# A gated scan in which TensorE instead of VectorE adds the first direction's output to the second's

## The chip, the core and the metric

The kernel runs on one core of a Trainium2 chip. The metric is the time of one execution in microseconds (us), on the device. The engines are called as in the profile: PE is TensorE (PEld its weight loads), DVE is VectorE, ACT is ScalarE, POOL is GpSimd, SP is SyncE. Each runs its own instructions in their order; semaphores make one wait for another.

## What is computed

The program is a two-layer hybrid block. The change lies in the first layer, in a gated linear attention (GLA) with 4 heads that scans 1280 tokens (256 of context, 1024 of latents) forward and, with other gates, backward; the two outputs are added:

```python
def step(s, inp):
    g = jnp.cumsum(gc, axis=2)
    ...
    o = jnp.einsum('bhij,bhjv->bhiv', att, vc) + jnp.einsum('bhik,bhkv->bhiv', qc * jnp.exp(g), s)
    s = s * jnp.exp(g_last[:, :, 0, :, None]) + jnp.einsum('bhjk,bhjv->bhkv', kc * jnp.exp(g_last - g), vc)
    return s, o
...
for d in range(2):
    f = (lambda t: t) if d == 0 else (lambda t: jnp.flip(t, axis=2))
    s_ctx = gla_final_state(f(kc), f(vc), f(lgc[d]))
    if ctx_out:
        oc = oc + f(gla_chunk_scan(f(qc), f(kc), f(vc), f(lgc[d]), zero))
    ol = ol + f(gla_chunk_scan(f(ql), f(kl), f(vl), f(lgl[d]), s_ctx))
```

## The kernel before

`gla_scan` is one stage between two barriers of all engines. The tokens are cut into 10 chunks of 128. `steps` walks 10 steps; in each, the forward direction takes one chunk and the backward direction another, coming from the other end. A step has 8 units `u`: direction `d = u // 4`, head `h = u % 4`. Step `s` and unit `u` are written (s,u) here.

Both directions write into one tile `o`. Who comes to a chunk first writes, who comes second adds. `steps` tells this by `fresh`: steps 0, 2, 3, 4 and 5 are fresh (first visits), steps 1, 6, 7, 8 and 9 are not (second visits): 40 units of each kind.

What a unit does, and where:

- PE, `decay`: sums of the log gates into PSUM, four products of 512 columns (L870), done two units ahead. ACT takes their exponential (L1008). DVE multiplies it into the queries (`query`, L1070), POOL into the keys (L843, three instructions).
- PE, `products` (L893 to L911): 48 small products, the scores. They wait for the queries and keys of their unit.
- DVE, `attention` (L1087): five masked copies pick the scores out of PSUM. The first waits for `tree_done`, that is for PE's `products`.
- PE, `turn` (L916): a transpose of the keys. It waits for the first of these five copies of its own unit. ACT copies it out (L1028).
- PE, `output` of the unit before: three products of 256 columns in float32, each run as two instructions: query times state (L922) and scores times values (L926), which accumulate in one PSUM region `O_PS`; keys times values (L929) into another.
- In a fresh step ACT copies `O_PS` to `o` (`keep_output`, L974). In a step that isn't fresh DVE adds it onto `o` (in `update`, L1098). Either raises `o_added`, for which the next unit's L922 waits.
- DVE, `update`: the new state (L1103), after L929.

PE's order within unit u is: `products(u)`, `decay(u+2)`, in units 2 and 6 the gate product of the next step (L861), `turn(u)`, `output(u-1)`. DVE's order is `attention(u)`, `query(u+2)`, `update(u-1)`, and in units 3 and 7 `gate_sum` (L1057), in units 4 and 0 `gate_low` (L1062). ACT's order is `fading(u)` (L967), `decay(u+2)`, the copy L1028, `keep_output(u-1)` in a fresh step, and then a part of the next step's gate: L982 in units 1 and 5, L988 in 2 and 6, L992 and L994 (the logarithm, for which `gate_sum` waits) in 3 and 7, L1000 in 4 and 0. Since `output(u-1)` stands in unit u, the last output of a step runs in the first unit of the next.

The order is written out by hand; no scheduler moves anything.

Of the kernel before, what the change touches and what calls it, by code (L numbers as in the profile page):

```python
# [26 lines left out]
ALU = mybir.AluOpType  # L27
# [7 lines left out]
NT = T // P  # L35
# [4 lines left out]
GH, GDK, GDV = 4, 128, 256  # L40
# [726 lines left out]
def gla_scan(c, qk, v, o, g1, gates, mask_d, w2_d, vr_d):  # L767
# [11 lines left out]
    nc, U = c.nc, 2 * GH  # L779
# [17 lines left out]
    E_PS, TREE_PS, DIAG_PS, O_PS, KS_PS, GATE_PS = 0, 2 * BANK, 4 * BANK, 5 * BANK, 6 * BANK, 7 * BANK  # L797
# [3 lines left out]
    def begins(s):  # L801
        return isinstance(s, int) and s == 0
# [24 lines left out]
    with c.stage() as block:  # L827
# [23 lines left out]
        def _(pe):  # L851
# [12 lines left out]
            def decay(s, u):  # L864
                d, h = divmod(u, GH)
                pe.wait_ge(lg_split, s * 2 + (d + 1))
                pe.wait_ge(e_set, s * U + u)
                for t in range(0, NBLK * P, BANK):
                    for n, a in enumerate((lg_hi, lg_lo)):
                        mm = pe.matmul(c.psf[:, E_PS + t:E_PS + t + BANK], a[:, d, h * P:(h + 1) * P],  # L870
                                       tree[:, d, t:t + BANK], start=(n == 0), stop=(n == 1))
                mm.then_inc(e_done, 1)
# [42 lines left out]
                pe.wait_ge(picked, s * (U * PICKS) + (u * PICKS + 1))  # L915
                pe.transpose(c.psf[:, TURN_PS:TURN_PS + P], kd[u % 2][:, (REST - LEVEL) * P:NKEY * P], c.ident[:, :]).then_inc(turned, 1)  # L916

            def output(s, u, chunk):
                d, h = divmod(u, GH)
                pe.wait_ge(o_added, s * U + (u + 1))  # L920
                pe.wait_ge(s_set, s * U + (u + U))
                pe.matmul(c.psf[:, O_PS:O_PS + GDV], qd[:, u % 4, CUM * P:(CUM + 1) * P], state[:, u, :],  # L922
                          start=True, stop=False)
                pe.wait_ge(picked, s * (U * PICKS) + (u + 1) * PICKS)
                vc = v[:, bass.ds(chunk[d], 1), h * GDV:(h + 1) * GDV]
                pe.matmul(c.psf[:, O_PS:O_PS + GDV], att[:, d, u % 2, :], vc, start=False,  # L926
                          stop=True).then_inc(o_done, 1)
                pe.wait_ge(kt_set, s * U + (u + 1))
                pe.matmul(c.psf[:, KS_PS:KS_PS + GDV], kt[:, u % 2, :], vc, start=True,  # L929
                          stop=True).then_inc(ks_done, 1)  # L930
# [4 lines left out]
            def body(pe, s, chunk, nxt, prev, fresh, prev_fresh):  # L935
                for u in range(U):
                    products(s, u, chunk)
                    if begins(s) and u == 1:
                        pe.wait_ge(v_first, 16)
                    if isinstance(s, int) and s == 2 and u == 1:  # L940
                        pe.wait_ge(v_rest, 16)
                    if u + 2 < U:
                        decay(s, u + 2)
                    elif nxt:
                        decay(s + 1, u + 2 - U)
                    if nxt and u in (2, 6):
                        if begins(s) and u == 2:
                            pe.wait_ge(w2_in, 16)
                        gate(s + 1, u // 4)
                    turn(s, u)  # L950
                    if u:
                        output(s, u - 1, chunk)
                    elif prev:
                        output(s + (-1), U - 1, prev)
            steps(pe, body, unrolled=True)
            output(NT - 1, U - 1, (NT - 1, 2))

        @block.scalar
        def _(act):
# [59 lines left out]
            def body(act, s, chunk, nxt, prev, fresh, prev_fresh):  # L1019
                for u in range(U):  # L1020
                    fading(s, u)
                    if u + 2 < U:
                        decay(s, u + 2)
                    elif nxt:
                        decay(s + 1, u + 2 - U)
                    act.wait_ge(turned, s * U + (u + 3))
                    act.wait_ge(ks_done, s * U + (u + 1))
                    act.activation(kt[:, u % 2, :], c.psf[:, TURN_PS:TURN_PS + P], ACT.Copy  # L1028
                                   ).then_inc(kt_set, 1)
                    if u and fresh:  # L1030
                        keep_output(s, u - 1, chunk)
                    elif not u and prev_fresh:
                        keep_output(s + (-1), U - 1, prev)
                    if nxt and u in (1, 5):
                        gate_input(s + 1, u // 4, nxt)
                    if nxt and u in (2, 6):
                        gate_size(s + 1, u // 4)
                    if nxt and u in (3, 7):
                        gate_log(s + 1, u // 4)
                    if nxt and u == 4:  # L1040
                        gate_high(s + 1, 0)
                    if prev and u == 0:
                        gate_high(s, 1)
            steps(act, body)

        @block.vector
        def _(dve):
# [41 lines left out]
                        c.psf[:, source:source + P])  # L1089
                    mm.then_inc(picked, 1)  # L1090

            def update(s, u, chunk, fresh):
                d, h = divmod(u, GH)
                if not fresh:
                    oc = o[:, bass.ds(chunk[d], 1), h * GDV:(h + 1) * GDV]
                    dve.wait_ge(o_done, s * U + (u + 3))
                    dve.wait_ge(o_added, s * U + 1)
                    dve.tensor_tensor(oc, c.psf[:, O_PS:O_PS + GDV].unsqueeze(1), oc, ALU.add  # L1098
                                      ).then_inc(o_added, 1)
                dve.wait_ge(ks_done, s * U + (u + 3))  # L1100
                dve.wait_ge(s_set, s * U + U)
                dve.wait_ge(fade_set, s * U + (u + 1))
                dve.scalar_tensor_tensor(state[:, u, :], state[:, u, :], fade[:, u % 4:u % 4 + 1],  # L1103
                                         c.psf[:, KS_PS:KS_PS + GDV], ALU.mult, ALU.add
                                         ).then_inc(s_set, 1)
# [6 lines left out]
            def body(dve, s, chunk, nxt, prev, fresh, prev_fresh):  # L1112
                for u in range(U):
                    attention(s, u)
                    if u + 2 < U:
                        query(s, u + 2, chunk)
                    elif nxt:
                        query(s + 1, u + 2 - U, nxt)
                    if u:
                        update(s, u - 1, chunk, fresh)  # L1120
                    elif prev:
                        update(s + (-1), U - 1, prev, prev_fresh)
                    if nxt and u in (3, 7):
                        gate_sum(s + 1, u // 4)
                    if nxt and u == 4:
                        gate_low(s + 1, 0)
                    if prev and u == 0:
                        gate_low(s, 1)
            steps(dve, body, unrolled=True)
            update(NT - 1, U - 1, (NT - 1, 2), False)  # L1130


def gla_finish(c, block, o, y_hi, y_lo, gnorm_d, vr_d):
# [1818 lines left out]
```

## Time and profile before

| | us |
|---|---|
| median of 3 runs (3330.34 to 3335.03) | 3333.17 |
| profiled execution, whole | 3332.93 |
| profiled execution, span of its instructions | 3331.2 |
| the scan's stage in it, from about 443 to 772 | 329 |
| one fresh step in it (from 585.51 to 617.75) | 32.24 |
| one step that isn't fresh (from 682.50 to 715.40) | 32.90 |

The span is 1.7 us shorter than the profiled execution. A step is measured here from the start of the transpose L916 in its unit 1 to that of the next step, so that it holds all of its outputs but none of the step before.

### The profile page before, as it was taken

The page shows a single profiled execution, that of the slowest core. Times are in us where ns is not written, and L with a number is a line of the kernel's source. Part 1 is how long each engine was busy: PE and PEld are TensorE (multiplying, and loading weights), DVE is VectorE, ACT ScalarE, POOL GpSimd, SP SyncE. Part 2 cuts the span into 40 slices and gives each one's busy share as a digit, 9 for nine tenths or more (in the row PEclk, how much of TensorE's full clock was granted, in tenths as well). Part 3 has the DMA queues.
Part 4 walks back from the last instruction along what each step waited for, and adds up shares of the span by engine and source line. Part 5 has one row for each costly group of instructions (what it writes and reads, how often), then busy time and mean ns, then how long its engine had stood idle before and what let it go on. Part 6 is the DMA issues. An engine that isn't in the chain of part 4 may idle for free. (4 is left out here: it accounts for less than half of the span.)

```text
span 3331.2 us, 56737 instructions
## 1 busy us (share of the span) xinstructions
PE 3022.0 (91%) x20258; PEld 2602.3 (78%) x20258; DVE 2027.3 (61%) x2829; ACT 1350.6 (41%) x2244; POOL 1530.6 (46%) x1161
## 2 busy tenths in 40 slices
PE   4999989996959999999998869999998799999999
PEld 3889966665849999999998647777777577778777
DVE  8987158898375555555464346666664565555555
ACT  3011155544144444444333335544442255445433
POOL 1322157772225555554764122212121267676787
PEclk8999999998969999999999879999999999999999
DMA  4557320003312232237332100000002122233734
GB/s 195 202 191 269 109 87 2 2 2 108 126 34 75 90 103 75 91 102 282 108 88 76 72 10 6 6 6 6 6 14 100 59 73 95 94 108 110 290 88 126
DMA packets 111704, 306.97 MB, mean 92 GB/s; under 512 B 12944, under 2 KB 26256, under 8 KB 108176
## 3 DMA queue, kind: packets, MB, share of 16 engines
q1 hardware_dynamic: 92208, 263.92, 23.6%
q10 hardware_dynamic: 19296, 40.26, 3.4%
q8 instruction: 140, 2.29, 0.3%
q14 instruction: 60, 0.49, 0.0%
HBM read 230.41 MB, written 73.73 MB: 91 GB/s over the span
## 5 line engine op out<-in xcount | busy, mean ns | idle before, releaser
L1625 PE MATMUL ps<-x_hi,w_hi 128*128 128x512 f32 (+3 forms) x1848 | 562.8, 343 | 62.6 <-DVE x_lo L1893 41.2
L1625 PE MATMUL ps<-x_hi,w_lo 128*128 128x512 f32 (+3 forms) x1848 | 554.9, 339 | 0.0
L1625 PEld LDWEIGHTS ps<-x_hi,w_hi 128*128 128x128 f32 x1848 | 333.2, 191 | 110.0 <-issue 50.8
L1625 PEld LDWEIGHTS ps<-x_hi,w_lo 128*128 128x128 f32 x1848 | 334.3, 191 | 25.0
L1508 POOL TENSOR_TENSOR w_lo<-up_raw,w_hi 128x512 fp32r<-128x512 f32 x176 | 235.9, 1345 | 220.5 <-ACT w_hi L1715 220.4
L2006 DVE TENSOR_TENSOR d_lo<-d_raw,d_hi 128x640 fp32r<-128x640 f32 (+1 forms) x154 | 205.4, 1341 | 213.3 <-ACT d_hi L1800 213.3
L1625 PE MATMUL ps<-x_low,w_hi 128*128 128x512 f32 (+3 forms) x1056 | 327.2, 337 | 0.0
L843 POOL TENSOR_TENSOR k_decayed<-decay,qk 128x256 f32<-128x256 f32 (+1 forms) x240 | 254.4, 1086 | 119.1 <-ACT decay L1008 95.7
L1544 POOL TENSOR_TENSOR dw_lo<-dn_a,dw_hi 128x512 fp32r<-128x512 f32 x154 | 218.1, 1418 | 158.9 <-ACT dw_hi L1797 158.7
L1642 PE MATMUL ps<-d_hi,dw_hi 128*128 128x320 f32 (+1 forms) x924 | 265.3, 342 | 21.9 <-DVE d_lo L2006 7.4
L1508 POOL TENSOR_TENSOR w_lo<-w_sum,w_hi 128x512 fp32r<-128x512 f32 x132 | 174.4, 1321 | 213.4 <-ACT w_hi L1715 213.4
L1642 PE MATMUL ps<-d_hi,dw_lo 128*128 128x320 f32 (+1 forms) x924 | 262.1, 338 | 0.0
L1642 PE MATMUL ps<-d_lo,dw_hi 128*128 128x320 f32 (+1 forms) x924 | 262.0, 338 | 0.0
L131 DVE CUSTOM_DVE_ANT_0 ps<-adaw_ring,cond,adab 128x1024 f32<-128x1024 f32 x128 | 203.9, 1593 | 55.0 <-DMA adaw_ring<-in_adaw 44.0
L1625 PE MATMUL ps<-x_lo,w_hi 128*128 128x320 f32 (+3 forms) x792 | 228.0, 343 | 0.0
L1797 ACT ACTIVATE dw_hi<-dn_a 128x512 fp32r (+1 forms) x154 | 97.1, 631 | 274.2 <-PE ps L1642 254.1
L1625 PEld LDWEIGHTS ps<-x_low,w_hi 128*128 128x128 f32 x1056 | 195.6, 190 | 13.2
L1966 DVE SCALAR_TENSOR_TENSOR conv<-ps,conv_w,conv 128x1023 f32<-128x1023 f32 (+1 forms) x132 | 130.1, 1013 | 122.1 <-ACT conv L1722 122.1
L1642 PEld LDWEIGHTS ps<-d_hi,dw_hi 128*128 128x128 f32 x924 | 162.2, 190 | 44.2 <-issue 18.5
L2729 DVE TENSOR_TENSOR pt_lo<-ps,pt_hi 128x512 fp32r<-128x512 f32 (+1 forms) x192 | 114.6, 597 | 129.8 <-ACT pt_hi L2627 129.3
L395 POOL TENSOR_SCALAR w_hi<-w_raw 128x1024 fp32r<-128x1024 f32 x26 | 32.4, 1247 | 339.2 <-PE ps L407 213.1
L672 PE MATMUL ps<-wvr_hi,h_hi 128*128 128x256 f32 x640 | 182.7, 285 | 4.5 <-ACTq L701 4.5
(290 smaller groups left out, 7999.3 us busy)
## 6 DMA issues: line engine op xcount, KB each, us to landing
up_raw<-in_up SPq DMA_DIRECT2D x88, 512.0 KB, 4.2
adaw_ring<-in_adaw SPq DMA_DIRECT2D x80, 512.0 KB, 4.2
d_raw<-blocks SPq DMA_DIRECT2D x77, 320.0 KB, 3.0
d_raw<-blocks SPq DMA_DIRECT2D x77, 256.0 KB, 2.7
dn_a<-in_dn SPq DMA_DIRECT2D x16, 1024.0 KB, 7.3
blocks<-t SPq DMA_DIRECT2D x44, 320.0 KB, 4.5
blocks<-t SPq DMA_DIRECT2D x44, 256.0 KB, 4.1
vr<-vr_out ACTq DMA_DIRECT2D x80, 128.0 KB, 2.5
```

Source lines behind the costliest of these rows:

```text
L131: return dve.tensor_tensor_reduce(junk, w, self.cond[:, j, :], 1.0, self.bias[:, n:n + 1], ALU.mult, ALU.add, self.c.mod[:, n, j:j + 1])
L395: pool.tensor_scalar(w_hi[:, s, :, :], raw[:, s, :, :], 1.0, 1.0, ALU.mult, ALU.mult).then_inc(hi_set, 1)
L672: mm = pe.matmul(c.ps[:, u % RING, 0:W], a[:, k, t * P:(t + 1) * P], b[:, s, k, :], start=(k == 0 and a is h_hi and b is w_hi), stop=(k == ...
L843: pool.tensor_tensor(kd[u % 2][:, lo * P:hi * P].rearrange("p (b t) -> p b t", t=P), e[:, u % 2, (LEVEL + lo) * P:(LEVEL + hi) * P].rearra ...
L1508: pool.tensor_tensor(w_lo[ring][:, :, :], source, w_hi[ring][:, :, :].bitcast(F32), ALU.subtract).then_inc(w_split, 1)
L1544: pool.tensor_tensor(dw_lo[w][:, :], part(sources[q], k), dw_hi[w][:, :].bitcast(F32), ALU.subtract).then_inc(dw_split, 1)
L1625: mm = pe.matmul(c.psf[:, place[pos] + at:place[pos] + at + m], a[:, k, :], b[:, k, at:at + m], start=(k == 0 and a is w_hi[ring] and b is ...
L1642: mm = pe.matmul(c.psf[:, home(q, m) + at:home(q, m) + at + size], a[:, m * P:(m + 1) * P], b[:, at:at + size], start=(at_first and q not ...
L1797: act.activation(dw_hi[w][:, :], sources[q][:, bass.ds(k * BANK, BANK)], ACT.Copy).then_inc(dw_hi_set, 1)
L1966: dve.scalar_tensor_tensor(y[:, half, a + 1:b], u(half)[:, a:b - 1], cw[:, bass.ds(f * 8 + half * 4, 1)], y[:, half, a + 1:b], ALU.mult, A ...
L2006: dve.tensor_tensor(d_lo[ring][:, :], d_raw[ring][:, :], d_hi[ring][:, :].bitcast(F32), ALU.subtract).then_inc(d_split, 1)
L2729: dve.tensor_tensor(pt_lo[:, k0:k0 + w, at], c.psf[:, T_PS[n]:T_PS[n] + w * P].rearrange("p (k t) -> p k t", t=P), pt_hi[:, k0:k0 + w, at] ...
```

## The change

In a step that isn't fresh PE now adds the first direction's output itself: between L922 and the scores' product, `output` multiplies the identity by the chunk of `o` that the first visit left, and accumulates into the same PSUM region. ACT then copies the sum out in every step, with `keep_output`, and DVE's add and its two waits go.

```diff
-            def output(s, u, chunk):
+            def output(s, u, chunk, fresh):
                 d, h = divmod(u, GH)
                 pe.wait_ge(o_added, s * U + (u + 1))
                 pe.wait_ge(s_set, s * U + (u + U))
                 pe.matmul(c.psf[:, O_PS:O_PS + GDV], qd[:, u % 4, CUM * P:(CUM + 1) * P], state[:, u, :],
                           start=True, stop=False)
+                head = slice(h * GDV, (h + 1) * GDV)
+                vc = v[:, bass.ds(chunk[d], 1), head]
+                if not fresh:
+                    pe.matmul(c.psf[:, O_PS:O_PS + GDV], c.ident[:, :], o[:, bass.ds(chunk[d], 1), head],
+                              start=False, stop=False)
                 pe.wait_ge(picked, s * (U * PICKS) + (u + 1) * PICKS)
-                vc = v[:, bass.ds(chunk[d], 1), h * GDV:(h + 1) * GDV]
                 pe.matmul(c.psf[:, O_PS:O_PS + GDV], att[:, d, u % 2, :], vc, start=False,
                           stop=True).then_inc(o_done, 1)
...
-                    if u and fresh:
+                    if u:
                         keep_output(s, u - 1, chunk)
-                    elif not u and prev_fresh:
+                    elif prev:
                         keep_output(s + (-1), U - 1, prev)
...
             steps(act, body)
+            keep_output(NT - 1, U - 1, (NT - 1, 2))
...
-            def update(s, u, chunk, fresh):
-                d, h = divmod(u, GH)
-                if not fresh:
-                    oc = o[:, bass.ds(chunk[d], 1), h * GDV:(h + 1) * GDV]
-                    dve.wait_ge(o_done, s * U + (u + 3))
-                    dve.wait_ge(o_added, s * U + 1)
-                    dve.tensor_tensor(oc, c.psf[:, O_PS:O_PS + GDV].unsqueeze(1), oc, ALU.add
-                                      ).then_inc(o_added, 1)
+            def update(s, u):
                 dve.wait_ge(ks_done, s * U + (u + 3))
```

PE, at the outputs of a step that isn't fresh, before (-) and now (+); the names are tiles, their numbers are buffers:

```order
 L916 MATMUL ps<-ident_58,k_decayed_144_3108 128x128
 L922 MATMUL ps<-state_3100,q_decayed_3106 128x256
-L926 MATMUL ps<-v_3097,att_3104 128x256
-L929 MATMUL ps<-v_3097,k_turned_3105 128x256
+L927 MATMUL ps<-o_3098,ident_58 128x256
+L930 MATMUL ps<-v_3097,att_3104 128x256
+L933 MATMUL ps<-v_3097,k_turned_3105 128x256
 L902 MATMUL ps<-q_decayed_3106,k_decayed_143_3107 64x65
 L902 MATMUL ps<-q_decayed_3106,k_decayed_143_3107 32x32
```

One product of 128 by 256 stands newly between the transpose and the next unit's scores.

ACT, around unit 3 of a step that isn't fresh, before:

```order
L988 ACTIVATE gate_log_3103<-ps 128x512
L966 REGISTER_ALU
L967 ACTIVATE fade_3109<-decay_3101 128x1
L1007 REGISTER_ALU
L1008 ACTIVATE decay_3101<-ps 128x1024
L1028 ACTIVATE k_turned_3105<-ps 128x128
L992 ACTIVATE gate_log_3103<-gate_log_3103 128x512
L994 ACTIVATE gate_log_3103<-gate_log_3103 128x512
```

and now, with other line numbers for the same work:

```order
L971 ACTIVATE fade_3109<-decay_3101 128x1
...
L1012 ACTIVATE decay_3101<-ps 128x1024
L1032 ACTIVATE k_turned_3105<-ps 128x128
L978 ISA
L978 ACTIVATE o_3098<-ps 128x256
L996 ACTIVATE gate_log_3103<-gate_log_3103 128x512
L998 ACTIVATE gate_log_3103<-gate_log_3103 128x512
```

The copy of `o` stands newly ahead of the gate's exponential and logarithm.

DVE, around units 3 and 4 of a step that isn't fresh, before:

```order
L1087 COPY_PREDICATED att_3104<-mask_3099,ps 128x128 x5
L1070 TENSOR_TENSOR q_decayed_3106<-decay_3101,qk_53 128x896
L1098 TENSOR_TENSOR o_3098<-ps,o_3098 128x256
L1103 SCALAR_TENSOR_TENSOR state_3100<-state_3100,fade_3109,ps 128x256
L1057 SCALAR_TENSOR_TENSOR ps<-ps,gate_log_3103 128x512
L1087 COPY_PREDICATED att_3104<-mask_3099,ps 128x128 x5
```

and now:

```order
L1092 COPY_PREDICATED att_3104<-mask_3099,ps 128x128 x5
L1075 TENSOR_TENSOR q_decayed_3106<-decay_3101,qk_53 128x896
L1101 SCALAR_TENSOR_TENSOR state_3100<-state_3100,fade_3109,ps 128x256
L1062 SCALAR_TENSOR_TENSOR ps<-ps,gate_log_3103 128x512
L1092 COPY_PREDICATED att_3104<-mask_3099,ps 128x128 x5
```

The add onto `o` is gone from between the query and the state.

## Rows read from the trace of the kernel before

**Rows 1.** The page's first part: busy time, share of the span, instructions, by engine.

```profile
PE 3022.0 (91%) x20258; PEld 2602.3 (78%) x20258; DVE 2027.3 (61%) x2829; ACT 1350.6 (41%) x2244; POOL 1530.6 (46%) x1161
```

**Rows 2.** Windows, a fresh step and another: length, PE, PEld, DVE, ACT, POOL, clock, DMA.

```profile
585.51:617.75 32.24, 30.43 (x477) 21.26 (x477) 27.90 (x61) 18.21 (x43) 25.33 (x25) 1.00 0.01 2
682.50:715.40 32.90, 30.44 (x477) 21.26 (x477) 29.79 (x69) 15.47 (x35) 25.45 (x24) 1.00 0.01 2
```

**Rows 3.** Timeline of PE: start, duration, transpose of unit 1, [idle before <-releaser].

```profile
488.68 0.33 PE L916 MATMUL ps<-ident,k_decayed 128*128 128x128 f32 x1 [0.46 <-DVE att L1087]
...
521.24 0.33 PE L916 MATMUL ps<-ident,k_decayed 128*128 128x128 f32 x1 [0.69 <-DVE att L1087]
...
649.79 0.33 PE L916 MATMUL ps<-ident,k_decayed 128*128 128x128 f32 x1 [0.41 <-DVE att L1087]
...
682.50 0.33 PE L916 MATMUL ps<-ident,k_decayed 128*128 128x128 f32 x1 [0.85 <-DVE att L1087]
...
715.40 0.33 PE L916 MATMUL ps<-ident,k_decayed 128*128 128x128 f32 x1 [0.87 <-DVE att L1087]
...
748.10 0.33 PE L916 MATMUL ps<-ident,k_decayed 128*128 128x128 f32 x1 [0.68 <-DVE att L1087]
```

**Rows 4.** Timeline of PE, the transposes of a fresh step, units 1 to 5.

```profile
585.51 0.33 PE L916 MATMUL ps<-ident,k_decayed 128*128 128x128 f32 x1 [0.61 <-DVE att L1087]
...
590.12 0.33 PE L916 MATMUL ps<-ident,k_decayed 128*128 128x128 f32 x1
...
593.58 0.27 PE L916 MATMUL ps<-ident,k_decayed 128*128 128x128 f32 x1
...
597.50 0.33 PE L916 MATMUL ps<-ident,k_decayed 128*128 128x128 f32 x1 [0.38 <-DVE att L1087]
...
601.63 0.33 PE L916 MATMUL ps<-ident,k_decayed 128*128 128x128 f32 x1 [0.54 <-DVE att L1087]
...
617.75 0.33 PE L916 MATMUL ps<-ident,k_decayed 128*128 128x128 f32 x1 [0.64 <-DVE att L1087]
```

**Rows 5.** Timeline of PE, the three products of one output.

```profile
593.69 0.60 PE L922 MATMUL ps<-state,q_decayed 128*128 128x256 f32 x2
...
594.13 0.59 PE L926 MATMUL ps<-v,att 128*128 128x256 f32 x2
...
594.56 0.59 PE L929 MATMUL ps<-v,k_turned 128*128 128x256 f32 x2
```

**Rows 6.** Timeline of ACT and DVE behind that output, in unit 3.

```profile
594.94 0.39 ACT L974 ACTIVATE o<-ps 128x256 f32 x1
...
595.20 0.64 ACT L992 ACTIVATE gate_log<-gate_log 128x512 f32<-128x512 f32 x1
...
595.88 0.63 ACT L994 ACTIVATE gate_log<-gate_log 128x512 f32<-128x512 f32 x1
...
596.54 0.70 DVE L1057 SCALAR_TENSOR_TENSOR ps<-ps,gate_log 128x512 f32<-128x512 f32 x1
...
597.15 0.97 DVE L1087 COPY_PREDICATED att<-mask,ps 128x128 f32<-128x128 int32 x3
```

**Rows 7.** Windows, four units of the last step.

```profile
749.66:763.27 13.61, 13.61 (x238) 10.30 (x237) 12.99 (x33) 5.12 (x12) 12.26 (x12) 1.00 0.01 4
```

**Rows 8.** Timeline of PE and DVE at the stage's end.

```profile
765.08 0.33 PE L916 MATMUL ps<-ident,k_decayed 128*128 128x128 f32 x1 [0.91 <-DVE att L1087]
...
768.03 0.33 PE L916 MATMUL ps<-ident,k_decayed 128*128 128x128 f32 x1 [0.48 <-DVE att L1087]
...
769.71 0.48 DVE L1103 SCALAR_TENSOR_TENSOR state<-state,fade,ps 128x256 f32<-128x256 f32 x1
...
770.33 0.67 PE L922 MATMUL ps<-state,q_decayed 128*128 128x256 f32 x2 [0.67 <-DVE state L1103]
...
771.91 0.48 DVE L1103 SCALAR_TENSOR_TENSOR state<-state,fade,ps 128x256 f32<-128x256 f32 x1
```

**Rows 9.** Instructions that write or read the tile `o`: duration ns min/median/max.

```profile
L1098 DVE TENSOR_TENSOR o<-ps,o x40: 410/417/425, 491.2 to 771.5; 128x256 f32<-128x256 f32 x40
```

More of the change, by code:

```diff
@@ L951, in body @@
                     if u:
-                        output(s, u - 1, chunk)
+                        output(s, u - 1, chunk, fresh)
                     elif prev:
-                        output(s + (-1), U - 1, prev)
+                        output(s + (-1), U - 1, prev, prev_fresh)
             steps(pe, body, unrolled=True)
-            output(NT - 1, U - 1, (NT - 1, 2))
+            output(NT - 1, U - 1, (NT - 1, 2), False)
         @block.scalar
@@ L1119, in body @@
                     if u:
-                        update(s, u - 1, chunk, fresh)
+                        update(s, u - 1)
                     elif prev:
-                        update(s + (-1), U - 1, prev, prev_fresh)
+                        update(s + (-1), U - 1)
                     if nxt and u in (3, 7):
@@ L1129, in _ @@
             steps(dve, body, unrolled=True)
-            update(NT - 1, U - 1, (NT - 1, 2), False)
+            update(NT - 1, U - 1)
 def gla_finish(c, block, o, y_hi, y_lo, gnorm_d, vr_d):
```

## The prediction

> **What bounds the kernel now.** I read the page's busy times first. PE is busy for 91% of the span and DVE for 61% [rows 1], but these are means over stages of different kinds, and the change touches one stage of 329 us alone. So I went to that stage, cut it into its ten steps by the transposes of unit 1 [rows 3, 4], and asked for the busy times of one fresh step and of one that isn't [rows 2]. These two are an experiment that the kernel before makes by itself. They hold the same work, except that in the fresh one ACT copies the output out, and in the other DVE adds it. The fresh step takes 32.24 us with DVE busy for 27.90, the other 32.90 with DVE busy for 29.79. PE is busy for 30.43 and 30.44 us. The changed kernel's second visits are fresh steps plus the identity products, so the fresh step is the base on which I build.
>
> Then I read the timeline of the fresh step, transpose by transpose [rows 4]. The reader is to see which transposes have an idle time in brackets. From 585.51 to 590.12 (4.61 us, with the gate's product in it) and on to 593.58 (3.46 us) there is none: PE ran without a gap, and what made the interval is PE itself. Before 597.50 and 601.63 PE sat idle for 0.38 and 0.54 us until DVE had picked the first scores: these intervals (3.92 and 4.13 us) are made by DVE, or by what DVE waited for. The second half of the step repeats this, with 0.64 us at its end at 617.75. So four intervals of eight belong to PE, and the other four to a loop through DVE in which PE has well under a microsecond to spare. Over a whole step PE is idle for 32.24 - 30.43 = 1.81 us, in the other kind of step for 2.46 us [rows 2]. That is the room for new work on PE, per eight units.
>
> **The change part by part.** *The identity product on PE, 40 times.* It has the shape and type of the products beside it, 128 by 256 in float32 as two instructions. Each of these shows 0.59 or 0.60 us, but they are pipelined, and what counts is the distance between starts: 593.69, 594.13, 594.56 [rows 5], that is 0.44 and 0.43. I take 0.435 us. Eight make 3.48 us per step. That is more than the 2.46 us in which PE is idle there, so the product can't hide in PE's waits, whatever DVE does.
>
> *DVE's add, 40 times, goes.* It took 0.417 us each [rows 9], 16.7 us in all. What it is worth on the path is read from the two kinds of step: 32.90 - 32.24 = 0.66 us for eight of them, since the intervals made by PE don't care.
>
> *ACT's copy in all steps.* It takes 0.39 us [rows 6], and ACT is busy for 15.47 of 32.90 us [rows 2], so the work itself costs nothing. Its wait does: it stands in ACT's order ahead of the next step's gate, and waits for the scores' product, which the identity product makes late. In unit 3 the path is: scores' product ends at 594.13 + 0.59 = 594.72 [rows 5], copy at 594.94, exponential at 595.20, logarithm from 595.88 to 596.51, DVE's gate sum from 596.54, DVE's first pick at 597.15 [rows 6], PE's transpose at 597.50 [rows 4]. With the identity product the scores' product ends at 595.16. The copy can't start before that, so it and all behind it come at least 0.22 us later (595.16 - 594.94), and at most 0.435. I take 0.35 here, since the copy began 0.22 us after its product and some of that is the semaphore's way; in unit 7, where the same path runs, I take the whole 0.435. In units 1, 2, 5 and 6 the interval is PE's own, and grows by 0.435. In units 0 and 4 the interval is DVE's, which starts 0.35 or 0.435 late but gets no longer; PE takes its product out of the 0.54 and 0.64 us in which it waited.
>
> So a second visit becomes 32.24 + 4 x 0.435 + 0.35 + 0.435 = 34.77 us. Against that stand the steps of before, from unit 1 to unit 1 [rows 3]: step 1, 521.24 - 488.68 = 32.56; step 6, 32.71; step 7, 32.90; step 8, 32.70. The losses are 2.21, 2.06, 1.87 and 2.07 us, together 8.21.
>
> *The last step* has no gate work, and PE runs through: four of its units show PE busy for 13.61 of 13.61 us [rows 7]. Units 1 to 4 grow by 0.435 each, 1.74. Before 765.08 PE waits 0.91 us for DVE, which hides the product of unit 5. From 765.08 to 768.03 scores, picks and transpose wait for each other in a ring through PE [rows 8]: 0.435. At the end the state at 769.71 starts when the third product ends, so it comes 0.435 later, the last output behind it too, and its own product is 0.435 longer: 0.87. DVE's add there lay beside that wait and gives nothing back; ACT's last copy (0.39) runs beside the last state (0.48) and is hidden by it. Sum 1.74 + 0.435 + 0.87 = 3.05.
>
> The stage gets 8.21 + 3.05 = 11.26 us longer. Behind it stands a barrier of all engines, so nothing later takes it back. The profiled execution took 3332.93 us, 0.24 below the median of the runs: 3332.93 + 11.26 = 3344.2 us.
>
> *Both ends of the cost.* From below: PE never waits. A half step of PE alone is 4.61 + 3 x 3.46 = 14.99 us [rows 4], a step 29.98, with eight products 33.46. Losses: 0.90, 0.75, 0.56 and 0.76, and 3.05 in the last step, together 6.02. From above: DVE's relief is worth nothing, and all 40 products lie on the path: 17.4 us. I take 11.26 because DVE's half of the loop is measured without its add, in the fresh steps. A gain below the lower end is excluded in the last step, where PE has no idle time, and elsewhere as far as the 2.46 us hold.
>
> **The rivals.**
>
> *DVE is the bound.* In the steps that aren't fresh DVE is busy for 29.79 of 32.90 us, 91%, while PE's weight loads fill 21.26, 65% [rows 2]. If every add lay on the path and the identity products fell into waits, 40 x 0.417 = 16.7 us would go: 3316.2 us. It decides if DVE sits in the ring in all eight units. For it speaks that PE waits for DVE's picks in half of the intervals; against it that the fresh step, which has no add, is only 0.66 us shorter, not 3.3. The Trainium skill, "Perfetto Trace Analysis", section "Identifying the Most-Contended Engine", says to judge TensorE by LDWEIGHTS busy % and not by matmul busy time, and to optimize the engine with the highest occupancy first; by it DVE is that engine and 3316.2 us would follow, where the rows give 3344.2. The intervals without a gap on PE speak against it here. 4%.
>
> *The product hides in PE's waits.* Then second visits take a fresh step's 32.24 us, -0.32, -0.47, -0.66 and -0.46, and the last step is unchanged: 3331.0 us, no change that can be told. Against it stand 3.48 us of work for 2.46 us of room. 5%.
>
> *PE becomes the only bound.* DVE's relief takes away its waits as well, and the lower end holds: 3332.93 + 6.02 = 3338.9 us. For it: DVE gets lighter in just these units. Against it: in the fresh steps it is as light, and PE waits all the same. 14%.
>
> *ACT's order gates everything.* The copy's wait pushes the gate's logarithm and high part, and through them DVE, in units 0 and 4 too; then each of 40 units pays 0.435 on top of before: 3332.93 + 17.4 = 3350.3 us. It decides if the gate's high part reaches DVE later than DVE's state. 12%.
>
> **How the numbers follow.** A measurement of this kernel tells some 0.2% (6.7 us) from no change. My forecast has 62%, and the 3% left over go to things in later stages that I don't see, a gain or a loss of some microseconds. Slower by over 0.2% (above 3339.8 us): the forecast, ACT's order and what of the rest falls there, 0.77. Within 0.2%: the hidden product, most of PE as the only bound, 0.19. Faster: 0.04. The range reaches from just below the lower end, 3338, to the upper end, 3350.3, with the runs' scatter of 2 us left out there since the case itself has only 12%; it leaves out the first two rivals and half of the last.
>
> **What would show it.** In the changed profile a second visit, from unit 1 to unit 1, should take about 34.8 us (33.5: PE alone; 32.2: hidden; 36.4: all on the path). The identity product should start 0.44 us behind L922, and the scores' product 0.43 behind it. In the last step the units without a wait should be 0.435 us longer. The transposes should still wait for DVE in two units of each half step, by 0.2 to 0.4 us, and the gate sum should follow ACT's logarithm at once. Fresh steps should keep their 32.2 us. I am wrong in kind if DVE's waits vanish and the step falls below 33.46 us, and wrong in size if the distance between the products isn't 0.435.

## The result: slower by 0.17%, a loss in the scan and a gain in a later stage

| | before | after |
|---|---|---|
| median of 20 runs each, us | 3332.99 | 3339.62 |
| lowest to highest | 3328.51 to 3338.21 | 3333.96 to 3348.65 |
| profiled execution | 3332.93 | 3340.01 |

The ratio is 1.0017, with an interval of 1.0010 to 1.0023: 6.6 us more, where 11.2 had been forecast. The time lies in the range, 4.6 us below the forecast. The two profiled executions, cut at the barriers of all engines, show that this is no small error in one place:

| stage | before, us | after, us | difference |
|---|---|---|---|
| the scan | 331.1 | 343.9 | +12.8 |
| the attention of the second layer | 637.8 | 628.3 | -9.5 |
| the last feed-forward block | 696.0 | 699.9 | +3.9 |
| the six others together | 1665.5 | 1665.3 | -0.2 |

The change touches no line of the attention. So there are two questions: is the scan's loss the one that was worked out, and what made a stage that starts 1.1 ms later 9.5 us shorter?

The page of after, its span, its busy line and the queue that carries instructions:

```profile
span 3338.2 us, 56875 instructions
...
PE 3039.0 (91%) x20338; PEld 2615.7 (78%) x20338; DVE 2022.2 (61%) x2789; ACT 1364.5 (41%) x2284; POOL 1525.4 (46%) x1161
...
q8 instruction: 123, 2.02, 0.2%
```

Against [rows 1] PE has 80 product instructions more (40 identity products of two each) and DVE and ACT have exchanged 40. The windows of after, a second visit and a fresh step, with the columns of [rows 2]:

```profile
688.33:723.16 34.83, 33.88 (x493) 24.30 (x493) 28.65 (x61) 18.35 (x43) 25.31 (x25) 1.00 0.01 2
608.76:641.00 32.24, 30.43 (x477) 21.26 (x476) 27.86 (x61) 18.19 (x42) 25.33 (x25) 1.00 0.01 2
```

The fresh step is as it was. In the second visit PE is busy for 33.88 of 34.83 us, 3.44 more than before, and idle for 0.95. Its transposes, units 1 to 7 and 0 and the next unit 1, answer to [rows 4]:

```profile
688.33 0.33 PE L916 MATMUL ps<-ident,k_decayed 128*128 128x128 f32 x1 [0.27 <-DVE att L1092]
693.40 0.33 PE L916 MATMUL ps<-ident,k_decayed 128*128 128x128 f32 x1
697.29 0.27 PE L916 MATMUL ps<-ident,k_decayed 128*128 128x128 f32 x1
701.54 0.33 PE L916 MATMUL ps<-ident,k_decayed 128*128 128x128 f32 x1 [0.29 <-DVE att L1092]
705.76 0.33 PE L916 MATMUL ps<-ident,k_decayed 128*128 128x128 f32 x1 [0.20 <-DVE att L1092]
710.78 0.33 PE L916 MATMUL ps<-ident,k_decayed 128*128 128x128 f32 x1
714.64 0.27 PE L916 MATMUL ps<-ident,k_decayed 128*128 128x128 f32 x1
718.89 0.33 PE L916 MATMUL ps<-ident,k_decayed 128*128 128x128 f32 x1 [0.26 <-DVE att L1092]
723.15 0.33 PE L916 MATMUL ps<-ident,k_decayed 128*128 128x128 f32 x1 [0.20 <-DVE att L1092]
```

In the first half the intervals are 5.07, 3.89, 4.25 and 4.22 us, where a fresh step has 4.61, 3.46, 3.92 and 4.13. The first two, with no wait at their end, grew by 0.46 and 0.43, the third by 0.33, the fourth by 0.09. In the second half they are 5.02, 3.86, 4.25 and 4.26, where the fresh step has 4.58, 3.43, 3.84 and 4.27: 0.44, 0.43, 0.41 and nothing. These are PE's four products of an output in after, start by start:

```profile
697.40 0.59 PE L922 MATMUL ps<-state,q_decayed 128*128 128x256 f32 x2
697.83 0.59 PE L927 MATMUL ps<-o,ident 128*128 128x256 f32 x2
698.26 0.59 PE L930 MATMUL ps<-v,att 128*128 128x256 f32 x2
698.69 0.59 PE L933 MATMUL ps<-v,k_turned 128*128 128x256 f32 x2
```

And ACT and DVE behind them, in unit 3, against [rows 6]:

```profile
698.98 0.38 ACT L978 ACTIVATE o<-ps 128x256 f32 x1 [0.23 <-PE ps L930]
699.26 0.62 ACT L996 ACTIVATE gate_log<-gate_log 128x512 f32<-128x512 f32 x1
699.92 0.63 ACT L998 ACTIVATE gate_log<-gate_log 128x512 f32<-128x512 f32 x1
...
700.58 0.70 DVE L1062 SCALAR_TENSOR_TENSOR ps<-ps,gate_log 128x512 f32<-128x512 f32 x1 [0.48 <-ACT gate_log L998]
701.19 0.97 DVE L1092 COPY_PREDICATED att<-mask,ps 128x128 f32<-128x128 int32 x3
```

The identity product starts 0.43 us behind L922 and the scores' product 0.43 behind that. ACT waits for it, and DVE's gate sum waits 0.48 us for ACT's logarithm and starts 0.03 after its end. The path in the prediction is there, link by link.

Five lengths serve for the comparisons below: steps 1, 6, 7 and 8, each from the transpose of its unit 1 to that of the next, and the last step to the end of its last state. They hold all 40 second visits. The rest of the scan is fresh steps (32.0 to 32.3 us in every kernel) and its first step, whose length changes between profiles (46.8 to 49.3 us from the barrier to the transpose of unit 1 of step 1) with no order by kernel.

| kernel | step 1 | 6 | 7 | 8 | last | sum | attention |
|---|---|---|---|---|---|---|---|
| before | 32.56 | 32.70 | 32.90 | 32.70 | 24.29 | 155.15 | 637.8 |
| after | 34.45 | 34.61 | 34.82 | 34.59 | 27.26 | 165.72 | 628.3 |
| before_again | 32.56 | 32.70 | 32.90 | 32.73 | 24.30 | 155.20 | 638.1 |
| after_again | 34.50 | 34.64 | 34.83 | 34.64 | 27.27 | 165.88 | 634.3 |
| copy_only | 31.86 | 32.09 | 32.23 | 32.02 | 24.06 | 152.26 | 637.9 |
| before_pe_pad | 32.55 | 32.73 | 32.88 | 32.67 | 24.31 | 155.14 | 637.3 |
| before_pad148 | 32.54 | 32.76 | 32.90 | 32.73 | 24.31 | 155.24 | 628.3 |
| after_pad96 | 34.46 | 34.62 | 34.80 | 34.64 | 27.25 | 165.77 | 637.9 |
| after_pad244 | 34.46 | 34.62 | 34.82 | 34.65 | 27.25 | 165.81 | 628.2 |
| product_twice | 37.34 | 37.30 | 37.41 | 37.52 | 30.67 | 180.24 | 637.9 |
| product_and_add | 34.28 | 34.29 | 33.55 | 33.56 | 27.23 | 162.92 | 628.2 |
| copy_late | 33.04 | 33.03 | 33.00 | 32.98 | 27.19 | 159.24 | 633.8 |
| mixed_pad | 31.88 | 32.06 | 32.23 | 32.03 | 25.17 | 153.38 | 628.4 |
| mixed8_pad | 31.88 | 32.12 | 32.22 | 32.04 | 25.22 | 153.47 | 630.5 |

### The profile page after: what moved, and what is told of

Same layout as the page of the kernel before. It is cut to its first block and busy times, and to the rows that moved or that the text cites. A ratio compares the mean times of both kernels' runs of the same rounds, so it can differ in the third digit from the quotient of the medians.

```text
span 3338.2 us, 56875 instructions
## 1 busy us (share of the span) xinstructions
PE 3039.0 (91%) x20338; PEld 2615.7 (78%) x20338; DVE 2022.2 (61%) x2789; ACT 1364.5 (41%) x2284; POOL 1525.4 (46%) x1161
```

## The experiments

### Is the scan's loss the product, the copy, or both?

**The two kernels again.** No edit; the runs tell what repeats.

> The kernel before, unchanged, profiled a second time. It tells what of the difference between the two profiles is scatter. The scan's ten steps should repeat: second visits of 32.56, 32.71, 32.90 and 32.70 us. The stage of the attention behind it took 637.8 us in the first profile of before and 628.3 in that of the changed kernel, with two loop rounds that begin 4.13 us late in the former. Theory A (where PE's instructions lie decides it): again 637.8 +- 1 with both late rounds. Theory B (scatter from execution to execution): another number of late rounds, anything from 628 to 640.

> The changed kernel, unchanged, profiled a second time and timed against before. Scan: second visits of 34.45, 34.60, 34.83 and 34.58 us again. Attention's stage: theory A (place of the instructions) 628.3 +- 1 and no late loop round; theory B (scatter) another value. Time against before: +5 to +8 us.

before_again took 3335.62 us (one time), after_again 3340.6 (ratio 1.0026, 1.0016 to 1.0036). The sum of second visits repeats within 0.2 us. In before the attention does too, with both late rounds (637.8 and 638.1 us), as theory A of the expectations said. In after it does not: 628.3 and 634.3 us for the same kernel, where theory A said 628.3 again.

**copy_only**: the change without its product.

```diff
-                if not fresh:
-                    pe.matmul(c.psf[:, O_PS:O_PS + GDV], c.ident[:, :], o[:, bass.ds(chunk[d], 1), head],
-                              start=False, stop=False)
```

> As the changed kernel, but without the identity product: ACT copies every output, and a second visit overwrites the first instead of adding (that addition is left out). It shows what DVE's relief is worth alone. My forecast's base: second visits fall to a fresh step's 32.24 us, the stage gets 1.9 us shorter than before. Rival (DVE is the bound): 0.417 us for each of 40 adds, 16.7 us shorter. PE's program is that of before, so theory A gives before's attention stage, 637.8 us with two late rounds; theory B gives any value from 628 to 640.

The median is 3332.3 us, ratio 0.9998 (0.9989 to 1.0007). Without DVE's 40 adds and with 40 copies more on ACT, the second visits become fresh steps, and the sum falls by 2.9 us, where 1.9 was expected. That is all that DVE's 16.7 us of adds were worth, so DVE is not the bound. The attention takes 637.9 us, as theory A said.

**product_twice**: the identity product in `for _ in range(2)`.

> The changed kernel with the identity product made twice in second visits (the first direction's output is then counted twice). PE as the pace: 0.435 us more for each unit less what PE still waits for DVE in it (0.2 to 0.29 us in four units of eight), so second visits of 37.0 to 38.1 us and 3.0 us more in the last step. If the product hid beside other work, they would keep 34.6 us.

3361.2 us (one time). The sum of second visits rises by another 14.5 us, 0.36 for each of 40 products: one more product is paid almost in full. The steps lie in the expected range; the last step grows by 3.4 us, where 3.0 was expected. The whole is 21 us above the profiled execution of after: the attention adds 9.6, on which more below, and the other stages together are some 3 shorter.

**product_and_add**: before, with the product on PE as well; DVE adds as before and ACT copies no second visit.

```diff
+                if not fresh:
+                    pe.matmul(c.psf[:, O_PS:O_PS + GDV], c.ident[:, :], o[:, bass.ds(chunk[d], 1), head],
+                              start=False, stop=False)
```

> The kernel before with the identity product put in and DVE's add left in place (the first direction's output is then counted twice). It shows what DVE's relief is worth beside the product. If DVE's relief matters as in the prediction, second visits take longer than the changed kernel's 34.6 us, by the 0.5 to 0.7 us which the add costs there in before, or more, since DVE's half of the ring is then late as well: 35.1 to 36.4 us. If PE is the only bound, they keep 34.6.

This missed: 35.1 us or more was expected for a second visit, and 34.28 came in steps 1 and 6 and 33.55 in steps 7 and 8. It holds PE's new products and all of DVE's old work, and is shorter than after. DVE's load can't be what makes a second visit 34.8 us long. What it lacks is ACT's copy ahead of the gate work.

**copy_late**: the whole change, but in second visits ACT does its part of the gate first and copies `o` out behind it.

```diff
-                    if u:
+                    if u and fresh:
                         keep_output(s, u - 1, chunk)
-                    elif prev:
+                    elif not u and prev_fresh:
                         keep_output(s + (-1), U - 1, prev)
...
+                    if u and not fresh:
+                        keep_output(s, u - 1, chunk)
+                    elif not u and prev and not prev_fresh:
+                        keep_output(s + (-1), U - 1, prev)
```

> The changed kernel with ACT's copy in second visits put behind the next step's gate work in ACT's order instead of ahead of it. By the prediction's term for ACT's order (0.35 in unit 3, 0.435 in unit 7) the gate's logarithm no longer waits for the identity product: units 3 and 7 fall from 4.25 and 4.26 us to PE's own pace of 3.86 to 4.0, second visits from 34.82 to about 34.2 us (step 7). Rival (a query on DVE that meets POOL's multiplications takes 1.8 instead of 1.1 us, and sets the ring's length): units 3 and 7 get shorter, but units 4 and 0 move with them, by up to 0.35 us either way: 33.5 us if the queries of units 3, 4, 7 and 0 come clear of POOL, as they did in product_and_add, 34.8 if they don't and lose elsewhere what units 3 and 7 gain.

The sum is 159.24 us: 4.1 above before instead of 10.6. The second visits take 33.0 us, where the prediction's term gave 34.2 and the rival 33.5 or 34.8: both missed. A window of copy_late, the eight units of a second visit, and one of product_and_add:

```profile
688.41:721.41 33.00, 33.00 (x494) 24.55 (x493) 26.18 (x60) 17.96 (x43) 25.22 (x24) 1.00 0.01 2
```

```profile
682.24:715.79 33.55, 33.50 (x493) 24.33 (x493) 28.66 (x69) 15.21 (x34) 25.38 (x25) 1.00 0.01 2
```

In copy_late PE is busy for 33.00 of 33.00 us: it is now the only bound. Its transposes of units 1 to 5 in step 7 show where the time went:

```profile
683.41 0.27 PE L916 MATMUL ps<-ident,k_decayed 128*128 128x128 f32 x1
688.41 0.33 PE L916 MATMUL ps<-ident,k_decayed 128*128 128x128 f32 x1
692.32 0.27 PE L916 MATMUL ps<-ident,k_decayed 128*128 128x128 f32 x1
696.13 0.27 PE L916 MATMUL ps<-ident,k_decayed 128*128 128x128 f32 x1
699.93 0.27 PE L916 MATMUL ps<-ident,k_decayed 128*128 128x128 f32 x1
```

No transpose waits any more. The first two intervals are nearly as in after (5.00 and 3.91 us); the other two fall from 4.25 and 4.22 to 3.81 and 3.80, below the 3.92 and 4.13 of a fresh step, which has no identity product. So in half of the units the product is paid in full, and in the other half it hides. Of the scan's 10.6 us 6.5 go with the place of ACT's copy. The 4.1 that stay are the products less what DVE's relief gives back; 2.9 of them lie in the last step, which has no gate work. The run moved the copy in all units and doesn't tell which of them matter. (Its total is one time, 3337.21 us, against 3328.84 for before beside it; its attention had one of the late rounds told of below.)

DVE is busy for 26.18 us there and for 28.65 in after, with the same instructions in both. The difference lies in the queries. Two pairs of after, each the query of DVE and POOL's keys of the same unit:

```profile
693.59 1.09 DVE L1075 TENSOR_TENSOR q_decayed<-decay,qk 128x896 f32<-128x896 f32 x1 [0.33 <-ACT decay L1012]
...
694.00 2.91 POOL L843 TENSOR_TENSOR k_decayed<-decay,qk 128x384 f32<-128x384 f32 x3 [1.40 <-PE ps L916]
...
702.56 3.23 POOL L843 TENSOR_TENSOR k_decayed<-decay,qk 128x384 f32<-128x384 f32 x3 [0.60 <-ACT decay L1012]
...
702.74 1.77 DVE L1075 TENSOR_TENSOR q_decayed<-decay,qk 128x896 f32<-128x896 f32 x1
```

A query that starts ahead of POOL's keys takes 1.09 us; one that starts behind them, because DVE came late, takes 1.77. It is so in each query of that step: four of eight are long, 11.61 us in all, against 10.30 in step 7 of before (1.32 to 1.71 each where long) and 8.74 in copy_late, where none is. In the whole scan of after 43 queries start ahead of POOL's keys and, but for one in the first step, take 1.08 or 1.09 us; the other 37 take 1.43 to 1.90. The copy makes ACT's logarithm late, that makes DVE late, and a late DVE meets POOL and gets later still. The Trainium skill, "GPSIMD Engine Reference", section "Key points", says that the two engines share their way into SBUF and contend when DVE's instruction has two inputs from there. A query has two, and the rows agree. A pair of copy_late, where DVE waits for ACT and so comes first:

```profile
701.27 1.09 DVE L1079 TENSOR_TENSOR q_decayed<-decay,qk 128x896 f32<-128x896 f32 x1 [0.15 <-ACT decay L1012]
...
701.41 3.20 POOL L843 TENSOR_TENSOR k_decayed<-decay,qk 128x384 f32<-128x384 f32 x3 [0.59 <-ACT decay L1012]
```

No run changed POOL's work alone. That the meeting goes with the late steps is shown; how much of the 6.5 us is due to it, and how much to the late logarithm by itself, is not told apart.

### Where the attention's 9.5 us went

In the attention, PE runs a loop whose rounds take two heads each. The windows below are two rounds of before, from ACT's first exponential of one head to that of the next but one:

```profile
2039.36:2179.72 140.36, 130.81 (x800) 109.12 (x799) 92.59 (x147) 71.31 (x137) 29.20 (x29) 1.00 0.02 7
2179.72:2324.25 144.53, 132.48 (x800) 110.59 (x799) 92.53 (x147) 71.30 (x136) 29.14 (x29) 0.99 0.02 6
```

The second does the same work and takes 4.17 us longer; in before there are two such late rounds, in after none. The place, in PE's timeline of before:

```profile
2184.04 0.28 PE L2496 MATMUL ps<-k_lo,q_hi 128*128 128x256 f32 x1
2186.69 0.38 PE L2523 MATMUL ps<-pt_hi,v_hi 128*128 128x256 f32 x1 [2.37 <-issue]
```

PE stands for 2.37 us with nothing to wait for. From 1.0 us after its return its products start 0.21 us apart instead of 0.12, for 3.4 us, at a granted clock of 0.50, the lower of its two levels (1.2 instead of 2.4 GHz):

```profile
2187.66:2191.07 3.41, 3.41 (x19) 3.41 (x18) 0.00 (x0) 0.00 (x0) 0.00 (x0) 0.50 0.00 0
```

That makes PE's busy time 1.67 us longer in this round. The page of before gives the hint:

```profile
q8 instruction: 140, 2.29, 0.3%
```

That queue carries instructions, 2.29 MB in 140 packets, 16 KB each. After has 123. The attention's stage has 32 of them in before, 13 in after, and 22 in after_again, which has one late round; the other stages have 108 and 110. In the first of the two rounds above before has 7, and before_pad148 (below) has as many there; it takes 140.4 us in both, so packets alone don't make a round late. In the second, the late one, before has these and before_pad148 none:

```profile
q8 instruction: 9, 0.15, 0.4%
```

One of these starts at 2183.83 us, 0.5 us before PE stops. The same holds in every profile here. In the six without a late round no such packet starts for 300 us in the middle of the stage; in the six with two, one comes at least every 54 us.

One theory: a late round is one in which the loop's code is fetched anew, and whether it must be depends on where PE's code lies. The change puts 160 PE instructions (40 products of two instructions each, with as many weight loads) ahead of it. The rival: the scan's new timing does it, or it is chance. Idle instructions in another stage move code without touching the scan.

**before_pe_pad**: 160 `nop` on PE in the output stage, ahead of the attention.

```diff
+            for _ in range(160):
+                pe.nop(nofuse=True)
```

> The kernel before with 160 empty instructions on PE right behind the scan's stage, where PE waits 9.84 us for DVE, so that all of PE's later instructions lie as far back as in the changed kernel, with the scan as it was. Theory A: the scan's stage keeps its 331 us, the output stage behind it grows by 0 to 5 us, and the attention's stage falls to 628.3 us without late rounds. Theory B: the attention's stage is not tied to this, and scatters as in the second profile of before.

A failed experiment: 3333.99 us, ratio 1.0006 (0.9997 to 1.0015), attention 637.3. The nops leave no row in the trace, and the program as it is built holds none of them: it has the same instructions as that of before. So the run is before once more and says nothing of either theory.

**before_pad148 and after_pad96**: the same place, with small products of one column that write to a corner of PSUM that isn't in use yet, 37 in one (148 instructions) and 24 in the other (96; with the change's 160 it stands 256 behind before).

```diff
+            for _ in range(37):
+                pe.matmul(c.ps[0:32, 6, 0:1], c.ident[:, 0:32], c.ident[:, 0:1], start=True, stop=True)
```

> The kernel before with 37 tiny float32 products (128 by 1, 32 columns of weights, 148 instructions on PE as the trace counts them) right behind the scan's stage, where PE waits 9.84 us for DVE. The 160 empty instructions of the run before_pe_pad don't appear in its trace, so they moved nothing. Theory A (where PE's code lies decides whether its loop in the attention's stage is fetched anew in each round): 13 or so instruction fetches in that stage instead of 32, no late loop round, the stage at 628 instead of 638 us, the whole 3324 us, that is 8 to 10 us under before, with the scan unchanged. Theory B (the fetches have to do with what the scan does, or are scatter): 32 fetches, 638 us, no change of the whole.

> The changed kernel with 24 of the same products (96 instructions) at the same place. With the 160 instructions of the identity products that makes 256, which at 64 bytes each is one instruction fetch of 16 KB as the trace shows them, so that the attention's loop lies as in before relative to the fetches. Theory A: 32 fetches and both late rounds return, the stage takes 638 us, and the whole shows the scan's full loss: 3333 + 10.6 = 3344 us, 4 us above the changed kernel. Theory B: nothing changes against the changed kernel, 3340 us.

The pages of the two, first before_pad148:

```profile
PE 3022.3 (91%) x20332; PEld 2602.1 (78%) x20332; DVE 2030.7 (61%) x2829; ACT 1351.3 (41%) x2244; POOL 1528.1 (46%) x1161
...
q8 instruction: 123, 2.02, 0.2%
```

```profile
PE 3042.0 (91%) x20386; PEld 2618.8 (78%) x20386; DVE 2021.6 (60%) x2789; ACT 1365.2 (41%) x2284; POOL 1528.2 (46%) x1161
...
q8 instruction: 141, 2.31, 0.3%
```

before_pad148 has the scan of before and the attention of after: no late round, 628.3 us. It takes 3327.05 us, ratio 0.9980 (0.9971 to 0.9989), with 37 products that compute nothing. after_pad96 has the scan of after and the attention of before, with two late rounds, 637.9 us: 3346.85 us, ratio 1.0040 (1.0027 to 1.0053). The same round in both, first before_pad148:

```profile
2182.61:2323.09 140.48, 130.82 (x800) 109.15 (x799) 92.50 (x147) 71.38 (x137) 29.20 (x29) 1.00 0.02 6
```

```profile
2188.11:2332.83 144.72, 132.50 (x800) 110.67 (x799) 92.50 (x147) 71.39 (x137) 29.18 (x29) 0.99 0.03 6
```

Both are what theory A said and theory B excluded (the total of before_pad148 was expected at 3324 us). So the attention's gain belongs to the place of the code, not to the scan.

**after_pad244**: the change with 61 small products (244 instructions), 404 = 256 + 148 behind before.

> The changed kernel with 61 tiny products behind the scan (244 instructions): 160 + 244 = 404 = 256 + 148, so that the attention's loop lies as in before_pad148. Attention's stage at 628.3 us without late rounds; against before_pad148 (0.998 of before) the scan's 10.5 us alone remain: 1.000 to 1.0025 of before, 3333 to 3341 us, without the long times that the changed kernel showed now and then. If the place of the code were not all that differs behind the scan, another value.

Its attention is the good one, 628.2 us with 124 packets on the page. Its median, 3339.86 us (ratio 1.0020, 1.0011 to 1.0029), is no lower than that of after, and single runs still reach 3346.9 us, where the long times of after (up to 3348.65) were expected to be gone: a miss. The median would fit if most runs of after have no late round either; the long runs then have another cause, which no run shows.

By shift: 0, 256 and 320 (product_twice) give 32 fetches and two late rounds, 148 and 404 give 13 and none. At 160 after and product_and_add have none, after_again and copy_late one: for the same code both come, so there something besides its place decides, and what it is stays open. (mixed8_pad below, at 148, has 13 and no late round, but its attention took 630.5 us.) The Trainium skill, "Runtime: NRT & Kernel Launch", section "Instruction fetch mechanics", says that instructions come in blocks of 16 KiB, 256 of them, that PE holds 2048, and that a taken branch to a target outside the current window of two pages waits for a fetch. The packet's size, the likeness of 148 and 404 and PE's idle time at the loop's return agree. The trace shows some 1765 instructions of PE in a round, its sequencer's included; by the 2048, as an estimate, they would be held wherever they lie, and the runs show that they are not.

### A version that beats both

**mixed_pad** takes the change only where PE has waits: the product and the copy for the last head of each direction in second visits (units 3 and 7, whose outputs run in units 4 and 0), DVE's add for the rest; 27 small products bring the shift to 148. **mixed8_pad** leaves the last step as before, with 29.

```diff
-                if not fresh:
+                if not fresh and h == GH - 1:
                     pe.matmul(c.psf[:, O_PS:O_PS + GDV], c.ident[:, :], o[:, bass.ds(chunk[d], 1), head],
...
+                if not fresh and h != GH - 1:
...
+                    dve.tensor_tensor(oc, c.psf[:, O_PS:O_PS + GDV].unsqueeze(1), oc, ALU.add
```

> A mixture: in second visits only head 3 of either direction takes the identity product and ACT's copy, whose work falls into units 4 and 0 where PE waits for DVE; the other heads keep DVE's add. 10 identity products (40 instructions) and 27 tiny products (108) make 148. Theory A: attention's stage 628 us. The scan: units 4 and 0 fall to a fresh step's 4.13 and 4.25 us (from 4.27 to 4.50), the others keep before's, so steps 1, 6, 7, 8 get 0.2 to 0.5 us shorter, the last step 0.9 longer; in sum about as before_pad148, at most 1 us better. Rival (the copy's wait on ACT costs its 0.435 here too): steps 0.2 to 0.6 us longer than before's.

> The mixture without its last step: in steps 1, 6, 7 and 8 head 3 of either direction takes the identity product and ACT's copy, in the last step DVE adds everywhere; 8 products (32 instructions) and 29 tiny ones (116) make 148. The steps of the mixture measured 0.66 to 0.70 us under before's, and its last step 0.9 over: so 2.7 us under before in the scan, and 9.5 in the attention, 12 us in all, 0.9965 of before, though 2.7 us alone can't be told from before_pad148 by the whole. Rival: the interval's order lets nothing through, 0.998.

mixed_pad takes 3328.24 us (0.9977, 0.9966 to 0.9987), mixed8_pad 3329.01 (0.9980, 0.9971 to 0.9989): both lie below both kernels, though 0.9965 was expected of the second. Nearly all of that is the code's place, since before_pad148 has the same ratio. In the scan, second visits get 0.6 to 0.7 us shorter each, more than the 0.2 to 0.5 expected, but mixed_pad's last step gets 0.88 longer. mixed8_pad did not mend that: 25.22 us, although DVE adds there as in before. There one query starts at 757.02 and takes 1.85 us, where in before the same one took 1.09; why it starts late there isn't shown. The scan's gain of 1.8 us can't be seen in the totals.

## Why the prediction was right about the scan and wrong about the rest

**The identity product's price** (0.435 us from start to start, not hidden): right. The distances are 0.43, and the units without a wait grew by 0.43 to 0.46. The rival in which it hides is out for the kernel as it was changed. But "can't hide in PE's waits, whatever DVE does" was too strong: in copy_late step 7 is only 0.77 us longer than in copy_only, for 3.48 us of products. The idle time of the windows, 1.81 or 2.46 us, was not a limit to what can hide.

**DVE's add is worth 0.66 us per step**: right, copy_only gave 0.61 to 0.70. The rival in which DVE is the bound is out: it was busy for 91% of the step, and 16.7 us taken from it gave 2.9. That is against the rule of the Trainium skill ("Perfetto Trace Analysis", "Identifying the Most-Contended Engine") that pointed to it in the prediction.

**The units where ACT's copy gates DVE** (0.35 and 0.435; nothing in units 0 and 4): right in size, 0.33 and 0.41, and at most 0.1 in units 0 and 4. The transposes wait for 0.29, 0.20, 0.26 and 0.20 us, where 0.2 to 0.4 was written.

**The steps**: 34.77 us was said for all, and 34.45, 34.61, 34.82 and 34.59 came. The loss is 1.89 + 1.91 + 1.92 + 1.89 = 7.61 us, not 8.21. The term that was too large is the base: 32.24 is step 4, while copy_only shows the bases of these steps as 31.86, 32.09, 32.23 and 32.02, together 0.76 less than four times 32.24.

**The last step**: 3.05 was said, 2.97 came. Its window of after:

```profile
757.80:785.04 27.24, 25.05 (x375) 19.47 (x375) 19.66 (x47) 10.10 (x26) 16.41 (x15) 1.00 0.01 2
```

Units 1 to 4, in which PE has no room [rows 7], grew by 0.44, 0.40, 0.43 and 0.41; unit 5 hid its product; the ring grew by 0.43 and the end by 0.86, where 0.435 and 0.87 were said.

So the scan lost 10.57 us by these five lengths, in four profiles of after's scan within 0.2, where 11.26 had been worked out.

**The rivals by their cause.** "ACT's order gates everything" was wrong in its price (0.435 for each of 40 units), yet its cause weighed more than the prediction saw: 6.5 of the 10.6 us go when the copy stands behind the gate. "PE is the only bound" is what copy_late then shows, with 33.0 us a step where its floor had been put at 33.46; that floor took one interval of 3.46 us for all six that have no gate product, and in copy_late, with the product of 0.435 in them, they take 3.80 to 3.91. The prediction took the fresh step's waits as given. They are a result of an order that could be changed.

**"Behind it stands a barrier of all engines, so nothing later takes it back"**: this step failed. The scan's lateness stayed in the scan, but the change's code moved the attention's loop, which stands behind the barrier. That gave back up to 9.5 us in the attention, by luck of 160 instructions; to things in later stages the prediction had given 3%. The total stays in the range with 1.6 us to spare, and lies just under the 3339.8 us where "slower by over 0.2%" begins, in the class that had been given 0.19. The sum by the table is +12.8 in the scan's stage (10.6 of it in the second visits, the rest in the first step, which scatters by 2.5 us), -9.5 and +3.7. Where the place is alike, the prediction's size holds: after_pad96 lies 14 us above the before that ran beside it (0.27 to 0.53%, 9 to 18 us), and after_pad244 against before_pad148, two ratios of 1.0020 and 0.9980, 13 us. Both centres lie above 10.6, which is within both intervals.

**What stays open.** Single profiles of the two feed-forward blocks differ by 6 us (889.5 to 895.3 and 695.1 to 701.3), those of the other stages by less than 2, with no order by kernel; I give no cause for the +3.9 in the last block. The attention's 9.5 us show as only 6 in the medians of before_pad148 (3332.75 to 3327.05) and as 7 in those of after_pad96 against after_pad244. Whether the runs without a profile have a late round less, or some, isn't seen.

## What to carry to other kernels

Before adding work to an engine, see what stands behind its waits: here moving ScalarE's copies of 0.4 us behind other work took back 6.5 of the 10.6 us that the change cost. When a total moves otherwise than the edited stage does, compare stage by stage, and look at the instruction queue and for idle time put down to "issue" at a loop's return; then move the code by a few idle products, and see in the trace that they are there, before believing the total. A base for a sum should be the same step in the other form, not a neighbour that looks alike.

## What the runs showed of the chip that was not expected

- The same 128x896 multiplication on DVE takes 1.09 us when it starts ahead of POOL's multiplications and up to 1.90 when it starts behind them, so an engine that is late gets later.
- A loop of some 1765 PE instructions runs its round in 140.4 us or in 144.5, depending on how much code was added ahead of it: shifts of 148 and 404 instructions are good, 0, 256 and 320 bad, 160 now one and now the other. In the bad places instruction packets arrive through every round, in the good ones only through the first of the loop's rounds.
- The stop of 2.37 us at the loop's return is followed, 1.0 us later, by 3.4 us at the lower clock, which cost another 1.7 us.
